# The sparse attention's values beside the large products, and the rounds of largest keys dealt out anew

## What was changed

`big_products` makes four groups of values in place of two: the two of the sparse attention first, evicted to `gvS`, from where SyncE stores them to a new array `dv_rows` in device memory, then the two of the GLA into the same buffer. `dsa_value_products` is gone. `StoredValues.load` loads `dv_rows` into `dvS` and `dv_new` in the block of the DSA norms, and `masks` runs there behind the first four squares. Of the 32 rounds 27 stand in `big_products`, four in `gla_prompt` (odd chunks) and one in `gla_sample`.

```diff
@@ -815,7 +815,7 @@
     return rows.rearrange("(j r) x -> r j x", r=8)[b]
 
 
-def head_norms(nc, S, tag, src, tiles, gains, ones, dim):
+def head_norms(nc, S, tag, src, tiles, gains, ones, dim, load=None, masks=None):
 
 
 
@@ -829,6 +829,11 @@
         squared, summed, logged, rstd_ready, scaled = add_sems(
             nc, *(f"{x}_{tag}" for x in ("hsquared", "hsummed", "hlogged", "hrstd_ready", "hscaled")))
         block = ctx.enter_context(nc.Block())
+
+        @block.sync
+        def _(sp):
+            if load:
+                load(sp)
 
         @block.scalar
         def _(act):
@@ -862,6 +867,8 @@
 
             for i in range(min(n, GROUP)):
                 square(i)
+            if masks:
+                masks(dve)
             for i in range(n):
                 dve.wait_ge(rstd_ready, i + 1)
                 dve.scalar_tensor_tensor(src[:, tiles[i], :], src[:, tiles[i], :], gains[i], rstd[:, i % R, :],
@@ -2187,7 +2194,7 @@
 
 
     ROUNDS = TOPK // 8
-    BESIDE_PRODUCTS, BESIDE_GLA, BESIDE_SAMPLE = 20, QT, 1
+    BESIDE_PRODUCTS, BESIDE_GLA, BESIDE_SAMPLE = 27, QT // 2, 1
 
     def __init__(self, nc, ctx, work, work_s):
         self.best = ctx.enter_context(nc.sbuf_tensor("best", [P, 7, 8], F32))
@@ -2213,10 +2220,8 @@
         for j, line in enumerate(self.lines):
             dve.match_replace(line, self.best[0:self.rows[j], j, :], line, TAKEN).then_inc(step, 1)
 
-    def masks(self, dve, step, rounds):
-        n = len(self.lines)
+    def masks(self, dve):
         for j, line in enumerate(self.lines):
-            dve.wait_ge(step, 2 * n * rounds + j + 1)
             t = QT - 1 - j
             dst = self.mask[:, WORK_AT[t]:WORK_AT[t] + (t + 1) * P] if t > 1 else line
             dve.tensor_scalar(dst, line, TAKEN, MASKED, ALU.not_equal, ALU.mult)
@@ -2228,6 +2233,7 @@
     with ExitStack() as ctx:
         W = Weights(nc, ctx, "cd")
         v_product, v_kept, round_step = add_sems(nc, "cv_product", "cv_kept", "topk_step")
+        dv_out = add_sems(nc, "dv_out0", "dv_out1")
         w = S.d["w_in_cd"][0]
         vps = S.ps[:, 3072:4096].rearrange("p (b c) -> p b c", b=2)
         block = ctx.enter_context(nc.Block())
@@ -2236,13 +2242,21 @@
         def _(sp):
             load_weight_pairs(sp, W, KD, 2, *w_pairs(w, CQ))
             load_weight_pairs(sp, W, KD, 6, *w_pairs(w, CG), before=2)
-            load_weight_pairs(sp, W, KD, 2, *w_pairs(w, CV), before=8)
+            load_weight_pairs(sp, W, KD, 2, *w_pairs(w, DV_), before=8)
+            load_weight_pairs(sp, W, KD, 2, *w_pairs(w, CV), before=10)
+            for m in range(2 * (QT + 1)):
+                g, t = divmod(m, QT + 1)
+                rows = P if t < QT else TS
+                sp.wait_ge(v_kept, m + 1)
+                sp.dma_start(S.dv_rows[t * P:t * P + rows, g * GW:(g + 1) * GW], gvS[0:rows, t, g * GW:(g + 1) * GW]).then_inc(dv_out[g], 16)
+            for g in range(2):
+                sp.wait_ge(dv_out[g], 16 * (QT + 1))
 
         @block.tensor
         def _(pe):
             multiply_pairs(pe, S, W, KD, 2, S.h)
             multiply_pairs(pe, S, W, KD, 6, S.h, before=2)
-            value_products(pe, S, W, vps, v_product, v_kept, 2, 8, token_tile)
+            value_products(pe, S, W, vps, v_product, v_kept, 4, 8, token_tile)
 
         @block.scalar
         def _(act):
@@ -2255,13 +2269,18 @@
                         act.wait_ge(W.product[j], i + (2 + before))
                         act.activation(dst[:, bass.ds(i * 2 + j, 1), :].rearrange("p a (c t) -> p (a c) t", c=3), slot(S, j), ACT.Copy).then_inc(W.free[j], 1)
                         W.high(act, j, i + (2 + before), KD)
-            keep_values(act, W, vps, lambda g, t: gvS[:, t, g * GW:(g + 1) * GW], v_product, v_kept, 2, 8)
+
+            def place(g, t):
+                if g >= 2 and t == 0:
+                    act.wait_ge(dv_out[g - 2], 16 * (QT + 1))
+                return gvS[:, t, g % 2 * GW:(g % 2 + 1) * GW]
+            keep_values(act, W, vps, place, v_product, v_kept, 4, 8)
 
         @block.gpsimd
         def _(pool):
             for j in range(2):
                 pool.sem_inc(W.lo_made[j], 1)
-            with pool.Fori(1, 11) as n:
+            with pool.Fori(1, 13) as n:
                 for j in range(2):
                     W.low(pool, j, n, KD)
 
@@ -2277,41 +2296,18 @@
     return line[:, t * P:t * P + P] if t < QT else line[:, SEQ:T]
 
 
-def dsa_value_products(nc, S, dvS, dv_new, keys):
-
-    with ExitStack() as ctx:
-        W = Weights(nc, ctx, "dv")
-        product, kept, round_step = add_sems(nc, "dv_product", "dv_kept", "topk_step_dv")
-        vps = S.ps[:, 3072:4096].rearrange("p (b c) -> p b c", b=2)
-        block = ctx.enter_context(nc.Block())
-
-        @block.sync
-        def _(sp):
-            load_weight_pairs(sp, W, KD, 2, *w_pairs(S.d["w_in_cd"][0], DV_))
-
-        @block.tensor
-        def _(pe):
-            value_products(pe, S, W, vps, product, kept, 2, 0, token_tile)
-
-        @block.scalar
-        def _(act):
-            for j in range(2):
-                W.high(act, j, 1, KD)
-            keep_values(act, W, vps, lambda g, t: (dvS[:, t] if t < QT else dv_new)[:, g * GW:(g + 1) * GW], product, kept, 2, 0)
-
-        @block.vector
-        def _(dve):
-            for j in range(2):
-                dve.sem_inc(W.lo_made[j], 1)
-                W.low(dve, j, 1, KD)
-            for j in range(2):
-                W.low(dve, j, 2, KD)
-            rounds = keys.ROUNDS - keys.BESIDE_PRODUCTS - keys.BESIDE_GLA - keys.BESIDE_SAMPLE
-            keys.start(dve, round_step)
-            with dve.Fori(0, rounds) as i:
-                keys.largest(dve, round_step, i)
-                keys.take(dve, round_step, i)
-            keys.masks(dve, round_step, rounds)
+class StoredValues:
+
+
+
+    def __init__(self, nc, S, dvS, dv_new):
+        self.S, self.dvS, self.dv_new = S, dvS, dv_new
+        (self.landed,) = add_sems(nc, "dv_landed")
+
+    def load(self, sp):
+        sp.dma_start(self.dvS[:, :, :], self.S.dv_rows[0:SEQ].rearrange("(t p) x -> p t x", p=P)).then_inc(self.landed, 16)
+        sp.dma_start(self.dv_new[:, :], self.S.dv_rows[SEQ:T]).then_inc(self.landed, 16)
+        sp.wait_ge(self.landed, 32)
 
 
 def gla_decays(nc, S, bT):
@@ -2460,14 +2456,16 @@
                 for b in range(2):
                     last = dve.tensor_copy(gT[:, b:4:2, c * P:(c + 1) * P], o_ps[:, b, 0:2, :])
                 last.then_inc(outs_kept, 1)
-                keys.largest(dve, round_step, c)
+                if c % 2:
+                    keys.largest(dve, round_step, c // 2)
                 dve.wait_ge(states, c + 1)
                 for f in range(2):
                     last = dve.scalar_tensor_tensor(st[:, f, :], st[:, f, :], el[:, f, c:c + 1], s_ps[:, f, :], ALU.mult, ALU.add)
                 last.then_inc(stepped, 1)
                 if c + 1 < QT:
                     mask(c + 1)
-                keys.take(dve, round_step, c)
+                if c % 2:
+                    keys.take(dve, round_step, c // 2)
 
         @block.tensor
         def _(pe):
@@ -3099,9 +3097,9 @@
             recycle_semaphores(nc)
             dvS = heads.enter_context(nc.sbuf_tensor("dvS", [P, QT, BANK], F32))
             keys.mask = heads.enter_context(nc.sbuf_tensor("taken_mask", [P, WORK], BF16))
-            dsa_value_products(nc, S, dvS, dv_new, keys)
+            values = StoredValues(nc, S, dvS, dv_new)
             given.h.close()
-            head_norms(nc, S, "qk1", big, list(range(4, 12)), [S.g_qk[:, 2:3]] * 4 + [S.g_qk[:, 3:4]] * 4, S.head_ones, DH)
+            head_norms(nc, S, "qk1", big, list(range(4, 12)), [S.g_qk[:, 2:3]] * 4 + [S.g_qk[:, 3:4]] * 4, S.head_ones, DH, load=values.load, masks=keys.masks)
             layer1_states(nc, S, big, dvS, dv_new)
             cached = CachedPages(nc, S, mixing)
             dsa_prompt(nc, S, big, keys.mask, dvS, cached)
@@ -3117,6 +3115,7 @@
     dram = lambda n, s: nc.dram_tensor(n, s, F32, kind="Internal").ap()
     S.x_spill = dram("x_spill", [P, KD, T])
     S.part_rows = dram("part_rows", [3, T, HPG, HEAD_ROW])
+    S.dv_rows = dram("dv_rows", [T, BANK])
     S.v_tokens = dram("v_tokens", [2, SEQ, GW])
     S.ab_line, S.dsa_line = dram("ab_line", [HPG, AB_LINE]), dram("dsa_line", [DSA_H, DSA_LINE])
     S.ab_copies, S.dsa_copies = dram("ab_copies", [HPG, P, AB_LINE]), dram("dsa_copies", [DSA_H, P, DSA_LINE])
```

## The computation

```python
cq, ck, cv, c_lr, c_gate, dq, dk, dv, iq, ik, iw = split_cols(h @ w_in, CD_SPLITS)
log_a = jax.nn.log_sigmoid((c_lr @ wa2 + ba).astype(F32)) / GLA_TAU
o_c, s_c = gla_chunked(cq * GLA_DK ** -0.5, ck, cv, log_a, s0)
o_c = rmsnorm(o_c, gla_g) * jax.nn.silu(c_gate)
dq, dk = rmsnorm(dq, qn), rmsnorm(dk, kn)
s = jnp.where(key_pos <= q_pos, indexer_scores(iq, iw, ik), -jnp.inf)
vals, idx = lax.top_k(s, 256)              # DSA: keys of each query
p = softmax(dq . dk[idx] * HEAD_DIM ** -0.5 + bias)
o_d = p . dv[idx]
mix = concat(o_c, o_d) @ w_out
```

## The kernel as it stood

| what | us |
|---|---|
| time, median of 3 runs (lowest, highest) | 3552.47 (3541.81, 3552.69) |
| the profiled execution, its time | 3551.79 |
| its span | 3550.0 |
| TensorE matmul busy over the span | 3130.3 (88%) |
| VectorE busy | 1665.9 (47%) |
| ScalarE busy | 914.0 (26%) |
| GpSimd busy | 111.4 (3%) |
| first matmul of the sparse values at | 2209.8 |
| last matmul of the sparse values starts at | 2268.0 |
| three rounds in that stage, start | 2240.91 |
| masks, the two groups | 2.68 + 0.68 |
| VectorE idle before the first scaling of the DSA norms | 5.86 |

### Its profile

The page is one execution under the profiler, slowest core; times in us unless marked ns, Lnnn a source line. Parts: engine busy times, 40 slices in busy tenths (PEclk is TensorE's granted clock), DMA queues, the critical chain, the costliest instruction groups (busy, mean ns, idle before and its releaser), DMA issues. The chain is left out here.

```text
span 3550.0 us, 49028 instructions
## 1 busy us (share of the span) xinstructions
PE 3130.3 (88%) x20157; PEld 2891.3 (81%) x20157; DVE 1665.9 (47%) x2392; ACT 914.0 (26%) x1421; POOL 111.4 (3%) x50
## 2 busy tenths in 40 slices
PE   6899759799999999995898444789979999999999
PEld 5898747599999999983898343656649999999998
DVE  3299334543323323435998694643224332332332
ACT  3146124433201111223111412245313321111110
POOL 0022100000000000000211000000000000000000
PEclk8999869899999999996999555889879999999999
DMA  4437162121111111121210001050452111111111
GB/s 139 117 117 263 60 177 99 50 90 48 47 44 45 44 45 47 42 79 23 54 47 19 7 7 43 1 168 13 148 169 96 48 42 47 47 40 49 45 41 70
DMA packets 281082, 246.43 MB, mean 69 GB/s; under 512 B 29553, under 2 KB 252754, under 8 KB 278874
## 3 DMA queue, kind: packets, MB, share of 16 engines
q1 hardware_dynamic: 270337, 211.81, 19.7%
q10 hardware_dynamic: 10618, 32.90, 2.7%
HBM read 216.09 MB, written 62.44 MB: 78 GB/s over the span
## 5 line engine op out<-in xcount | busy, mean ns | idle before, releaser
L234 PE MATMUL ps<-h_given,w_parts_given 128*128 128x352 f32 x6048 | 979.8, 324 | 0.0
L234 PEld LDWEIGHTS ps<-h_given,w_parts_given 128*128 128x128 f32 x6048 | 979.0, 188 | 0.0
L234 PE MATMUL ps<-hidden_ffn,w_parts_given 128*128 128x352 f32 x4176 | 686.1, 327 | 20.4 <-DVE w_parts_given L210 20.4
L234 PEld LDWEIGHTS ps<-hidden_ffn,w_parts_given 128*128 128x128 f32 x4176 | 684.3, 190 | 21.4 <-issue 21.4
L210 DVE TENSOR_TENSOR w_parts_given<-w_given,w_parts_given 128x1024 fp32r<-128x1024 f32 (+2 forms) x154 | 181.9, 1181 | 626.4 <-ACT w_parts_given L206 626.4
L206 ACT ACTIVATE w_parts_given<-w_given 128x1024 fp32r<-128x1024 f32 (+2 forms) x154 | 158.0, 1026 | 915.7 <-PE ps L234 871.6
L1759 DVE TENSOR_TENSOR home<-home,ps 128x1056 f32<-128x1056 f32 (+1 forms) x64 | 80.3, 1254 | 431.8 <-PE ps L234 408.4
L234 PE MATMUL ps<-h_given,w_parts_cd 128*128 128x352 f32 x1152 | 189.2, 327 | 10.3 <-POOL w_parts_cd L210 10.3
L234 PEld LDWEIGHTS ps<-h_given,w_parts_cd 128*128 128x128 f32 x1152 | 188.9, 191 | 10.4 <-issue 10.4
L2214 DVE MATCH_REPLACE8 work<-best,work 128x1024 f32<-128x1024 f32 (+2 forms) x192 | 165.4, 864 | 0.0
L737 DVE SCALAR_TENSOR_TENSOR yT<-uT,taps,yT 128x1024 f32<-128x1024 f32 x120 | 155.1, 1292 | 0.0
(11 more groups left out here) (414 smaller groups left out, 3511.2 us busy)
## 6 DMA issues: line engine op xcount, KB each, us to landing
kv_early<-in_cache_dsa_kv SPq DMA_DIRECT2D x92, 256.0 KB, 3.0
w_given<-in_w_ffn_gate SPq DMA_DIRECT2D x44, 512.0 KB, 3.8
w_given<-in_w_ffn_up SPq DMA_DIRECT2D x44, 512.0 KB, 3.8
w_given<-in_w_ffn_down SPq DMA_DIRECT2D x32, 448.0 KB, 3.6
w_cd<-in_w_in_cd SPq DMA_DIRECT2D x20, 512.0 KB, 3.9
w_qk<-in_w_in_ab SPq DMA_DIRECT2D x18, 512.0 KB, 4.7
kv_late<-in_cache_dsa_kv SPq DMA_DIRECT2D x36, 256.0 KB, 3.1
x_spill<-home SPq DMA_DIRECT2D x2, 4224.0 KB, 13.6
```

The costliest lines, as they stand in the source:

```text
L234: last = pe.matmul(S.ps[:, j * 1536 + at:j * 1536 + at + size], w[:, k, j, :], x[:, k, t:t + size], start=k == 0 and n == 0, stop=k == kt ...
```

## On the chip

Run time went down by 1.1%.

| | before | after |
|---|---|---|
| time, median (lowest to highest), us | 3548.07 (3541.81 to 3552.69), 4 runs | 3507.53 (3503.48 to 3509.77), 4 runs |
| ratio, 95% interval | | 0.9889 [0.9872, 0.9907] |
| span of the profiled execution, us | 3550.0 | 3506.1 |

What follows compares the result with a forecast made beforehand. Each stage between indexer and sparse attention was taken to end with its slowest engine, VectorE beside the products. The terms summed as 3552.5 + 77 - 84 - 27 = 3518 us, range 3503 to 3536.

Steps and rivals of the forecast that it cites:

- Seven more rounds beside the products: Stage of the large products: seven added rounds carry VectorE to 2028.4, past TensorE's values at 2018; 77 us more.
- The removed stage: Separate stage of the sparse values, gate's end to query norms: of 86.3 us some 2 stay; 84 us less.
- The gated attention with four rounds instead of eight: Gated attention: first chunk 10.6 us, each later pair 25, as chunks without a round still wait; 27 us less.
- the masks and the load back of the stored values: Query and key norms: both moved pieces lie in waits there, so the sum has no term for them.
- strongest way to slower: Late SyncE stores, TensorE losing its lead, sparse attention starting at the lower clock: together 50 us, ending at 3568.

## Review

### Why the prediction was right, and where it was short

The main cause: the values of the sparse attention on TensorE and the rounds of largest keys on VectorE (each finds the eight largest scores that a query has left), which had each lengthened a stage of its own, now run beside each other in the stage of the large products. Before, the values had 86.3 us of their own between the gate of the gated attention and the query and key norms; afterwards 1.5 us are left there, 84.7 less. Four rounds have left the gated attention, 27.9 us less. In return the products take 77.2 us more, and not the sum of both, because VectorE's 27 rounds (340.4 us) and TensorE's products with four groups of values (333.7 us to the last eviction) run at the same time.

The prediction added up just these three terms and took 3518 us from them. It came out 10.5 us above the measured 3507.53: 4.4 us of that are its start, 3552.5, the median of three runs where four gave 3548.07, and the rest is gain that it had not counted. The three terms stood:

- Seven more rounds beside the products: forecast 77 us, measured 77.2. VectorE's 27 rounds end 340.4 us after they begin, 12.61 us a round, and the last value is evicted 6.7 us ahead of that; 10 us had been forecast.
- The removed stage: forecast 84, measured 84.7.
- The gated attention with four rounds instead of eight: forecast 27, measured 27.9. The first chunk, without a round, takes 9.5 us (10.6 was forecast), a pair with one round 25.1 (25). A chunk without a round is not shorter by the whole round, since VectorE then waits for TensorE's scores, 2.95 us, and outputs, 1.94 us.

That neither part alone gives the gain was shown by separating them. With the values moved alone, and the rounds dealt as before (23 beside the products, eight in the gated attention), the kernel took 3533.05 us beside 3546.30, 13.3 less: the products then end with TensorE's values, 70 us later than before, and VectorE is idle for the last 43 us. With the rounds dealt anew alone it took 3577.01, 30.7 more: 77 us are added beside the products, and the values' stage is only 12 us shorter, as its TensorE work remains. Together they gain 40.5 us, though the two alone sum to a loss of 17.4. Four rounds that move into the 43 idle microseconds cost the products 7.2 us (345.6 to 352.9) and give 27.9 back in the gated attention.

The prediction put the masks and the load back of the stored values at nothing, as they would lie in waits of the norms. They do: norms and stores take 49.5 us after, 49.4 before; put at the end of the norms, the masks lengthen them by 4 us (one run).

The prediction's strongest way to slower, 50 us in all, was that SyncE would issue the stores only after the last weight loads, that TensorE would lose its lead by it and that the sparse attention would then start at the lower clock. Its first step was real, the second was not. SyncE issued the 18 stores from 1954.7 us on, right behind the last weight load at 1954.1, and ScalarE's eviction of the third group ended an 11.3 us wait on them: it came 7.7 us after its group's first matmul (1954.05 to 1961.76), the second group's 5.5 (1919.79 to 1925.29). TensorE lost nothing by it: its four groups of values began at 1885.42, 1919.79, 1954.05 and 1988.30, 34.4, 34.3 and 34.3 us apart. That the prompt's sparse attention would start at a lower clock did not come to much: from its start to the sample's first turned page it took 192.5 us, 190.8 before, 1.7 us more.

One term was missing from the sum: the stage of the sample's sparse attention, which the diff does not touch, takes 120.9 us in place of 126.5. The three terms make 35.4 us. With these 5.6, less the 1.7 us lost in the prompt's sparse attention, they make 39.3, which is what the two traces differ by from the first round on; the medians differ by 40.5. TensorE's clock falls to the lower of its two levels, 1.2 GHz, in the products of bias and mask there, and after the change it falls later in them and is back sooner: over the stage the mean granted clock is 0.82 of the full 2.4 GHz, before it was 0.78. It is not spread: two traces of the changed kernel show 120.9 and 120.7, two of the kernel before 126.5 and 126.6. It went with the rounds rather than with the values (126.5 with the values moved alone, 120.9 with the rounds dealt anew alone), and it was 124.2, at a clock of 0.80, in the one trace in which the masks stood at the end of the norms. What in the earlier course fixes the moment of the fall stays open. The 4.6 us by which the first round began earlier in the first trace of after are spread: a second trace of the kernel before began it 7.3 us earlier than the first.

### What to carry to other kernels

Where stages end on all engines, cost a change by which engine ends last in each. Work laid beside another stage is not free: the values moved alone took their 84 us away but added 70 to the products, because TensorE ended last there already. The gain comes when the other engine then sits idle and work that lengthened a third stage can fill its idle tail. Moved work costs nothing while it fills that tail (here 43 us of VectorE) and its full length after that, so deal it out until both engines end together. Test the halves of such a change apart, since one alone can lose (here 30.7 us).

### What the runs showed of the hardware

TensorE's clock fell while the engine was busy: in the trace of after it was busy for 10.00 us of the 10 from 2514.9 and again of the 10 from 2524.9, at a granted clock of 0.90 and then 0.50 of the full 2.4 GHz. The fall came in the midst of matmuls that read 33 and 32 rows. A pair of them with 32 rows took 2.07 us behind the fall in the trace of before, 1.12 us ahead of it in that of after. The page "TensorE: Matmul & The Clock Gate" of the Trainium skill (Part 1: The HAM clock gate) says that the default state is throttled and activity releases the throttle; here the engine was at work for the whole of both stretches, so busy time as the profile counts it did not keep the clock up, and the measurement decides.

VectorE's rounds kept their length beside GpSimd's work: beside the products they took 12.61 us each, 20 in 252.2 us before and 27 in 340.4 us after, while GpSimd, making the low parts of the weights, was busy for 47.8 us from the first round to the products' end before and 57.1 us from the first to the last round after. In the removed stage, where GpSimd did nothing, the second and third rounds took 12.62 and 12.61 us (ends at 2253.48, 2266.10 and 2278.71). The page "SBUF — State Buffer" of the Trainium skill (SBUF: two separate sides) says that within the engines only VectorE and GpSimd contend, for one shared pair of ports, and VectorE only in a two-port mode or with two inputs in that memory; a round's instructions read one line of scores at a time, and their equal length agrees with it.
